# A weight tile of one chunk of 128 rows in place of two, in rings of twice as many slots

**Profiler page.** How to read it: one execution, slowest core, us unless ns; L and a number is a source line. 1 busy time by engine, 2 the same in 40 slices (tenths; PEclk the granted TensorE clock), 3 DMA queues, 4 the chain that set the end, 5 groups by cost and what they waited for, 6 DMA issues and landing times.

```text
span 2254.9 us, 28986 instructions
## 1 busy us (share of the span) xinstructions
PE 2172.3 (96%) x11637; PEld 1846.0 (82%) x11637; DVE 1264.6 (56%) x1835; ACT 1105.1 (49%) x1781; POOL 149.6 (7%) x150
## 2 busy tenths in 40 slices
PE   8999989999999999999999999999999999988989
PEld 6789878878888888888887888889988888877877
DVE  5454555575445555555556444655467557866555
ACT  5443445564443444444445445554455556665423
POOL 1001020001000000000000000000002000001231
PEclk9999999999999999999999999999999999999999
DMA  7645545455556566565655666655557645544225
GB/s 231 199 145 160 160 131 187 165 168 182 191 187 196 186 190 189 187 193 187 205 195 183 202 190 179 208 146 141 174 181 230 220 141 158 169 138 148 66 77 196
DMA packets 202470, 393.53 MB, mean 175 GB/s; under 512 B 12753, under 2 KB 51929, under 8 KB 200928
## 3 DMA queue, kind: packets, MB, share of 16 engines
q1 hardware_dynamic: 194896, 361.66, 52.2%
q0 software_dynamic: 7264, 29.95, 3.8%
q10 hardware_dynamic: 176, 0.07, 0.0%
HBM read 383.17 MB, written 8.45 MB: 174 GB/s over the span
## 4 chain that ended last, share of the span: by engine, by line
PE 89%; DVE 5%; ACT 4%; issue 1%; DMA 1%; POOL 0%; ACTq 0%; DVEq 0%
PE gemm L1158 26%; PE gemm L1160 26%; PE gemm L1159 26%; PE bank L1141 4%; DVE w_lo L2091 1%; ACT w_hi L1674 1%; PE bank L1236 1%; ACT arena L1987 1%; PE bank L1551 1%; PE bank L1263 0%; PE bank L1262 0%; PE bank L1541 0%; PE bank L1261 0%; PE bank L1557 0%; DMA w_raw<-in_w_in 0%
## 5 line engine op out<-in xcount | busy, mean ns | idle before, releaser
L2091 DVE TENSOR_TENSOR w_lo<-w_raw,w_hi 128x1024 fp32r<-128x1024 f32 (+5 forms) x712 | 870.9, 1228 | 726.6 <-ACT w_hi L1674 725.8
L1674 ACT ACTIVATE w_hi<-w_raw 128x1024 fp32r<-128x1024 f32 (+5 forms) x712 | 726.8, 1025 | 651.6 <-PE gemm L1160 606.2
L1158 PE MATMUL gemm<-w_hi,xA_hi 128*128 128x512 f32 (+6 forms) x1952 | 764.6, 392 | 11.6 <-DVE w_lo L2091 9.4
L1160 PE MATMUL gemm<-w_hi,xA_lo 128*128 128x512 f32 (+6 forms) x1952 | 745.4, 382 | 0.0
L1159 PE MATMUL gemm<-w_lo,xA_hi 128*128 128x512 f32 (+6 forms) x1952 | 745.2, 382 | 0.0
L1158 PEld LDWEIGHTS gemm<-w_hi,xA_hi 128*128 128x128 f32 x1952 | 372.0, 191 | 73.3 <-DVE w_lo L2091 12.7
L1160 PEld LDWEIGHTS gemm<-w_hi,xA_lo 128*128 128x128 f32 x1952 | 370.9, 190 | 61.0
L1159 PEld LDWEIGHTS gemm<-w_lo,xA_hi 128*128 128x128 f32 x1952 | 372.1, 191 | 55.9
L1158 PE MATMUL gemm<-w_hi,xB_hi 128*128 128x512 f32 x896 | 355.1, 396 | 0.0
L1160 PE MATMUL gemm<-w_hi,xB_lo 128*128 128x512 f32 x896 | 350.1, 391 | 0.0
L1159 PE MATMUL gemm<-w_lo,xB_hi 128*128 128x512 f32 x896 | 349.5, 390 | 0.0
(11 more groups left out here) (341 smaller groups left out, 1230.5 us busy)
## 6 DMA issues: line engine op xcount, KB each, us to landing
w_raw<-in_w_up SPq DMA_DIRECT2D x128, 512.0 KB, 3.7
w_raw<-in_w_down SPq DMA_DIRECT2D x128, 512.0 KB, 4.0
w_raw<-in_ev_w_in SPq DMA_DIRECT2D x112, 512.0 KB, 3.6
w_raw<-in_w_in SPq DMA_DIRECT2D x64, 512.0 KB, 3.8
w_raw<-in_od_w_in SPq DMA_DIRECT2D x64, 458.0 KB, 3.7
w_raw<-in_w_out SPq DMA_DIRECT2D x32, 512.0 KB, 3.8
w_raw<-in_ev_w_out SPq DMA_DIRECT2D x32, 512.0 KB, 4.2
w_raw<-in_od_w_in SPq DMA_DIRECT2D x32, 512.0 KB, 4.3
```

The costliest lines, as they stand in the source:

```text
L1158: pe.matmul(out, xh, hi, start=(k0 + j == 0), stop=False)
L1160: t = pe.matmul(out, xl, hi, start=False, stop=(k0 + j == nk - 1))
L1674: act.activation(k.w_hi[:, j % SPLIT_SLOTS, 0:GRAN * w], piece, ACT.Copy).then_inc(s["w_hi_made"], 1)
L2091: dve.tensor_tensor(k.w_lo[:, slot, cols], k.raw[:, j % RAW_SLOTS, cols], k.w_hi[:, slot, cols].bitcast(F32), ALU.subtract).then_inc(s["w_ ...
```

**Timings so far.**

| | before |
|---|---|
| median of 3 runs | 2260.34 us (2260.05 to 2261.81) |
| the profiled execution's own time | 2256.55 us |
| its span | 2254.9 us |
| TensorE busy | 2172.3 us, 96% of the span |
| VectorE busy | 1264.6 us, 56% |
| ScalarE busy | 1105.1 us, 49% |
| `w_lo` subtractions (L2091) | 712, 870.9 us busy |
| `w_hi` roundings (L1674) | 712, 726.8 us busy |
| chain of waits, by engine | TensorE 89%, VectorE 5%, ScalarE 4%, issue 1%, DMA 1% |
| of it, by line | L2091 1.5%, L1674 1.0% |
| DMA read from HBM | 383.17 MB, 174 GB/s over the span |

**Reference program.**

```python
def first_block(x, ...):
    h = rmsnorm(x, g_mix_pre)
    mix = hybrid_mixer(h, w_in, w_out, ...)      # proj = h @ w_in (2048x5920); four attentions; o @ w_out
    x = x + rmsnorm(mix, g_mix_post)
    h2 = rmsnorm(x, g_mlp_pre)
    y = jnp.square(jax.nn.relu(h2 @ w_up)) @ w_down    # 2048x8192, 8192x2048
    return x + rmsnorm(y, g_mlp_post)

def second_block(x, ...):
    x = x + even_layer(x, ev_norm, ev_w_in, ..., ev_w_out)   # proj = rmsnorm(x) @ w_in ; ... ; y @ w_out
    x = x + odd_layer(x, od_norm, od_w_in, ..., od_w_out)
    return x
```

**Patch.** A tile is one chunk (`GRAN`). Each ring has twice as many slots of half the size, and the split stands 9 tiles ahead of its product, in slots of the halved size. The emission still goes on by steps of two chunks, each now with two splits and two products by turns. The term with `last` keeps splits out of the queue ahead of an evacuation, counted in the smaller tiles.

```diff
--- before.py
+++ after.py
@@ -21,10 +21,11 @@
 NEG = -1e30
 HD = 64
 HEADS = 8
-GRAN = 2
-RAW_SLOTS = 4
-SPLIT_SLOTS = 5
-AHEAD = 4
+GRAN = 1
+STEP = 2
+RAW_SLOTS = 8
+SPLIT_SLOTS = 10
+AHEAD = 9
 N_LEVELS = 7
 N_CMP = 15
 CMP_STRIDE, CMP_LEN = 16, 32
@@ -275,18 +276,20 @@
         for g, (c0, w) in enumerate(groups):
             group = self.n_group
             self.n_group += 1
-            for k0 in range(0, nk, GRAN):
-                i = self.n_tile
-                self.n_tile += 1
-                last = evac == "evac_normed" and g == len(groups) - 1 and k0 + GRAN >= nk
-                self.split_ahead(i + 1 + AHEAD - last)
-                pair = [chunks[k0 + j] for j in range(GRAN)]
-                while any((x, c) not in self.ready for c in pair):
-                    yield
-                self.add("product", i=i, group=group, w=w, k0=k0, nk=nk, x=x, chunks=[(c, self.ready[x, c]) for c in pair])
+            for k1 in range(0, nk, STEP):
+                step = [chunks[k1 + j] for j in range(STEP)]
+                for k0 in range(k1, k1 + STEP, GRAN):
+                    i = self.n_tile
+                    self.n_tile += 1
+                    last = evac == "evac_normed" and g == len(groups) - 1 and k1 + STEP >= nk
+                    self.split_ahead(i + 1 + AHEAD - (i % STEP + 1) * last)
+                    while any((x, c) not in self.ready for c in step):
+                        yield
+                    part = [chunks[k0 + j] for j in range(GRAN)]
+                    self.add("product", i=i, group=group, w=w, k0=k0, nk=nk, x=x, chunks=[(c, self.ready[x, c]) for c in part])
                 self.last_tile[name] = i
                 self.run_later()
-                if k0 + GRAN < nk:
+                if k1 + STEP < nk:
                     yield
             while room is not None and not room():
                 yield
@@ -383,7 +386,7 @@
         for g, n in enumerate((1, 2, 2, 2)):
             self.feed(0, g)
             if g == 0:
-                self.split_ahead(2)
+                self.split_ahead(4)
             if g < 3:
                 self.add("first_x", g=g + 1)
             for _ in range(n):
```

**Effect.** New time over old: 1.0072, so slower.

The changed kernel takes 2275.49 us (median of 4 runs, 2272.58 to 2279.49) against 2260.2 us before (median of 4): a ratio of 1.0072, 95% interval 1.0056 to 1.0088, some 15 us slower. The prediction was 2266 us, in the range 2252 to 2281 us.

A forecast was written before the change was run, and what follows sets the result against it. The prediction took TensorE to bound the kernel. Added roundings and subtractions cost 10 us, earlier first matmuls give back 5 us, and the second rounding's wait costs 1 us: +6 us, 2266 us, range 2252 to 2281 us.

The forecast's parts named there:

- the wait: In the three lead-ins, ScalarE's second half of a rounding waits for the product just queued, delaying evacuations and side work: 1 us.
- TensorE bounds the kernel: In the long feed-forward stretch TensorE is busy for 721 of 730 us; bytes and matmuls stay as they are.
- most added work falls into idle time: ScalarE and VectorE mostly stand idle until a tile is used up, so nearly all their added work is hidden.
- the main term of the sum: Over the span, 712 more roundings and subtractions each: 5.5 us and 4.6 us of added work show, together 10 us.
- the prediction's shares: Roundings' and subtractions' parts of the chain of waits, 3.1% and 3.9% of their busy time, applied to the added work.
- the finer ring: At four or five places, with the kernel's start, the first matmul starts about 1.1 us sooner, giving back 5 us.
- The added busy time: With 712 more roundings and subtractions each, ScalarE gets about 176 us more work and VectorE about 118 us.
- The forecast of +6 us: Whole kernel: the sum of losses and gains is +6 us, 2266 us; chance of slower by over 0.2% is 0.54.

**Why the prediction had the side right and the cause wrong.**

**The cause of the 15 us.** With half tiles in ten slots and a split 9 tiles ahead, the second rounding of every step needs the slot that the first half of the product just queued is still reading. ScalarE stands in its queue until that half is done, VectorE's subtraction stands behind it, and the attention's copies, exponentials and scalings, which follow in the same queues, come late; TensorE then finds its small attention products not ready. The changed kernel with the split 8 tiles ahead took 2256.81 us, with 11 slots 2256.6 us, against 2275.49 us: the wait costs 19 us. Put into the kernel before, beside halved roundings and subtractions, it costs 19.4 us (2279.06 against 2259.62 us). Without it the change is about 3 us faster than the kernel before (2256.81 against 2259.47 us in 25 runs beside it, ratio 0.9986, interval 0.9977 to 0.9996), so the net is some +15 us.

**Right: TensorE bounds the kernel, and most added work falls into idle time.** The feed-forward stretch held the same 3240 matmuls in the same 730 us while VectorE did 42 us more in it (443.69 against 402.12 us).

**Wrong: the main term of the sum.** The prediction charged the fixed cost of the added instructions with 10 us, by taking the roundings' and subtractions' share of the chain of waits (1.0% and 1.5% of the span) as the share of added work that would show. The runs show no such cost. With each rounding and subtraction of the kernel before made in halves, ScalarE was busy 65.2 us and VectorE 54.5 us longer; by the prediction's shares, 3.1% and 3.9% of added work, that is 4.1 us, but the kernel took 2259.62 against 2259.47 us (ratio 1.0001, interval 0.9992 to 1.0011, so at most some 2.5 us). The change with the split 8 tiles ahead has 102.4 and 73.3 us more and was 2.7 us faster than the kernel before, though there a gain of the finer ring could hide a small cost. A share of the chain says which instruction came last at a place, not that more work there makes the end later. That idle time behind such places takes up the delay is a likely reason; it was not tried by itself. The added busy time was put too high as well: 176 and 118 us were estimated, 127 and 101 us came by the groups' sums.

**Mis-sized: the wait.** The prediction named the wait of the second rounding for the first half of the product just queued, saw that it holds up side work behind it, and gave it 1 us, in the three lead-ins (where a layer's products begin) alone. It measured 19 us. It was not counted in the attentions, where every step has side work behind the split. In the traces of the change with 9 and with 8 ahead, cut at the same matmuls, 13.2 of 18.9 us lie in the attentions (346.3 against 333.1 us), 2.5 us before them and 3.2 us after. Of the 13.2 us, 10.8 us are idle time of TensorE (24.7 against 13.9 us).

**Roughly right: the finer ring gives some time back.** 5 us were forecast. The change with 8 ahead is 2.8 us faster (2256.81 us) than the kernel before with halved roundings and subtractions (2259.62 us), from which it differs by its smaller transfers and the finer slots, and in that its halves stand apart more often. TensorE's waits for weights were 9.4 us before, 8.2 us with the halves in large tiles, 5.1 us in the change and 5.7 us with the split 8 tiles ahead. Which of the differences gave the time back was not tried.

**The forecast of +6 us** came from a term of 10 us, where the runs show next to nothing, and one of 1 us that was 19. Errors of opposite sign partly cancelled, and that 2275.49 us still fell in the range is luck. So is the side: without the 10 us the same sum gives 4 us faster, and it was the wait, priced at 1 us, that made the kernel slower.

**What to carry to other kernels.**

When tiles are halved and rings doubled, work out for every split which product frees its slot, and where in the program that product stands: a slot count equal to the distance ahead plus one is just enough for a step of one tile, and one too few for a step of two. A wait in an in-order queue is charged to whatever stands behind it; look there, in the stretch with the most side work, and not at the engine's idle share: here 13.2 of 18.9 us lay in the attentions. Here 102 us more on ScalarE and 73 us more on VectorE stood in a kernel that was no slower (2256.81 against 2259.47 us), while waits such as that of 1.71 us ahead of the attentions' work cost 19 us in all.

**What the runs showed of the hardware.**

The fixed part of an instruction shows well. Single subtractions of 512 columns took 0.69 us and of 1024 columns 1.23 us, so doubling adds 0.54 us and some 0.15 us is fixed; roundings took 0.63 and 1.06 us, some 0.20 us fixed. The Trainium skill, on the page "VectorE: DVE Perf Modes", section "The TRN2 errata", says that operations of both engines with operands in SBUF pay such a fixed latency on every instruction, and advises tiles of at least 512 elements for that; the traces agree on the fixed part. Here it showed in the engines' time and not in the kernel's: 2259.62 us with the kernel before's roundings and subtractions in halves, against 2259.47 us. The subtraction of 1024 columns, in the kernel before:

```profile
112.56 1.23 DVE L2091 TENSOR_TENSOR w_lo<-w_raw,w_hi 128x1024 fp32r<-128x1024 f32 x1 [1.89 <-ACT w_hi L1674]
```

Part of a record's time does not hold up the next instruction. Where the two halves of a rounding ran back to back, the second started 0.1 us before the record of the first ended (0.52 us after its start, for a length of 0.62 us), and 712 more roundings kept ScalarE busy 65.2 us longer, 0.09 us each. In the change, where the halves more often stand apart, they kept it busy 122.4 us longer, 0.17 us each.

In the attentions of the changed kernel a lower clock came with the idle time, but the wait accounts for only part of it. There TensorE was idle 10.7 us longer than before and its matmuls were busy 9.7 us longer, at a granted clock of 0.96 against 0.98. One piece of it in the changed kernel's windows: TensorE is idle for 1.85 us of 9.60 us, and then 3.40 us stand at half clock, that is at 1.2 GHz, with TensorE busy throughout.

```profile
200.00:209.60 9.60, 7.75 (x63) 6.83 (x53) 4.41 (x13) 2.25 (x5) 0.83 (x2) 1.00 0.31 84
209.60:213.00 3.40, 3.40 (x13) 3.40 (x12) 1.12 (x2) 1.06 (x2) 1.02 (x2) 0.50 0.67 175
```

With the split 8 tiles ahead, and so without the wait, the same stretch had TensorE idle for only 13.9 us and still a clock of 0.96, with the matmuls busy for 319.2 us, against 321.6 us in the change and 311.9 us before. In the kernel before with roundings and subtractions in halves, putting the wait in took them from 313.3 to 319.6 us. Each figure is from one profiled execution; why the clock was lower without the wait stays open.
